# First layer of a two-layer backbone: the slab steps of the next mixer's shift and scale move behind the routers, the placement and the token table

## The chip, the cores and the metric

The kernel runs on one core of a Trainium2 chip. A core has five engines, each with an instruction stream of its own: TensorE (PE; its weight loads are shown as PEld), VectorE (DVE), ScalarE (ACT), GpSimd (POOL) and SyncE (SP, which here only issues transfers). They meet through semaphores; transfers run on 16 DMA engines. The metric is the device time of one execution in microseconds (us), the median over several runs.

## The reference

Two trunk layers work on 1024 tokens of 1024 channels. Layer 0 mixes tokens by a Fourier transform, layer 1 by a short gated convolution; each is followed by a mixture of 16 experts, of which every token takes two:

```python
sh1, sc1, g1, sh2, sc2, g2 = jnp.split((silu_c @ w_ada[i] + b_ada[i])[:, None, :], 6, axis=-1)
hx = _rmsnorm(x, norm_mix[i]) * (1 + sc1) + sh1
yx = mixer(hx)                       # Fourier in layer 0, convolution in layer 1
x = x + g1 * yx
hx = _rmsnorm(x, norm_ffn[i]) * (1 + sc2) + sh2
x = x + g2 * _moe(hx)                # sigmoid router, best group of 4, top 2 experts in it
```

`sh1` and `sc1` of layer 1 do not depend on the tokens, only on `c` and the first 2048 columns of `w_ada[1]`. They can be worked out at any time before layer 1 begins.

## The kernel before

**Stages of a layer.** The mixer's output is added to the tokens, normalised and scaled by DVE (`hidden`), turned by PE (`hidden_transposed(m)`, eight tiles of 128 tokens), copied out of PSUM by ACT (`HTM`) and multiplied with the router's weights (`router(m)`, L1945). ACT makes sigmoids of the scores in two lots, of tiles 0 to 5 and of 6 and 7; DVE picks the experts (`route_tokens(0)`, then `(1)`) and writes `BOTH`. PE counts the tokens of each expert (L2009), DVE turns the counts into numbers of slots (`NSLOT`), and PE works out places from them (L2011 to L2017). From the places DVE makes one-hot tables (`SLOTTOK`, `ROWHOT`, in two halves; `SLOTW`). PE multiplies them to the token table (L2028, 16 products in two halves of 8, semaphore `table_mm`) and to the table of weights (L2033). DVE copies the token table into `TOKI` (L1478), POOL gathers the tokens of slot 0 by it (`XG`, L662), and, when those have landed, the tokens of slot 1. Then come some 23 expert slots of 128 tokens (gate and up products, L2061; down product, L2075 and L2081).

**The slab steps.** The shift and scale of layer 1's mixer are worked out by PE in layer 0, in eight steps `mixer_slab(k)` (L1760). Each has four matmuls (eight records in the profile) of one slab of `w_ada[1]`, 128 x 2048 numbers, 1 MB, against a strip of `SC`, and adds to bank 1 of PSUM. SP loads the slabs. Slabs 0 to 5 have places of their own; slabs 6 and 7 come into the places of 2 and 3, so that their loads wait on SP for steps 2 and 3 (`slab_used`), and steps 6 and 7 wait for both loads. ACT copies bank 1 into `MIXER` after step 7 (`mixer_ready`), and PE waits for this copy before it turns the tokens of slot 0 into banks 0 and 1.

**What else hangs on the slab steps.** Slabs 4 and 5 lie where ACT writes the rounded weights of the first expert, so that ACT waits for step 5 first:

```python
if layer == 0:
    act.wait_ge(slab_used, 6)
for i in range(PIECES):
    nc.scalar.activation(piece_of(WH[0], i), raw_piece(place_of(layer, 0), i), ACT.Copy).then_inc(w_high, 1)
```

DVE subtracts these pieces from the raw weights (`weights_low`, L1453). In layer 0 it does pieces 0 and 1 ahead of its wait for the token table and pieces 2 and 3 after `routed`, the last semaphore of routing. `SCZ`, the strips that all eight slab steps read, lies where pieces 2 and 3 are written.

**Spare matmuls.** `keep_running(n, b)` (L1743) issues n matmuls of constants into a bank that nobody reads (two records each). They stand at places where PE would wait.

**Order.** Every engine's order is written out by hand; nothing is planned at run time except the choice of expert by slot. SP's stream is in order too: behind the load of slab 7 stands its wait for the stored hidden rows (`h_written`), then the first down weights (`load_down(0, 0)`), then a wait for the first gather and the loads of the third expert.

Of the kernel before, what the change touches and what calls it, by code (L numbers as in the profile page):

```python
# [25 lines left out]
NT = SEQ // P  # L26
NC = D // P
# [100 lines left out]
def backbone(nc, x, c, w_ada, b_ada, norm_mix, norm_ffn, fourier_w_out, conv_w_in, conv_w, conv_w_out,  # L128
# [6 lines left out]
    def sem(name):  # L135
        return top.enter_context(nc.semaphore(name))
# [173 lines left out]
    def bank(i, n=1):  # L310
        return PS[:, i:i + n, :].rearrange("p b n -> p (b n)")
# [24 lines left out]
    sc_strips, slab_used, mixer_ready = sem("sc_strips"), sem("slab_used"), sem("mixer_ready")  # L336
# [39 lines left out]
    def piece_of(t, i):  # L376

        return t[:, :, 2 * i:2 * i + 2, :].rearrange("p j c f -> p j (c f)")
# [5 lines left out]
    def place_of(layer, e):  # L384

        return (e + 1 - layer) % 3

    def slab_place(k):

        return k if k < 6 else k - 4  # L390
# [9 lines left out]
    def raw_piece(at, i):  # L400

        return RAW3[:, ds(at, 1), :, 2 * i:2 * i + 2, :].rearrange("p r j c f -> p (r j) (c f)")
# [729 lines left out]
    def _(dve):  # L1132
# [178 lines left out]
        for layer in range(2):  # L1311
# [138 lines left out]
            def weights_low(s, par, e, pieces=range(PIECES)):  # L1450
                for i in pieces:
                    dve.wait_ge(w_high, s * PIECES + (b * PIECES + i + 1))
                    V.tensor_tensor(piece_of(WL[par], i), raw_piece(e, i), piece_of(WH[par], i).bitcast(f32),  # L1453
                                    ALU.subtract).then_inc(w_low, 1)
# [64 lines left out]
            def first_xt_low(k):  # L1519
                half = slice(k * (NC // 2), (k + 1) * (NC // 2))  # L1520
                dve.wait_ge(xt_act, b + layer + k + 1)
                V.tensor_tensor(XTL[:, half].rearrange("p c n -> p (c n)"), bank(k),
                                XTH[:, half].rearrange("p c n -> p (c n)").bitcast(f32),
                                ALU.subtract).then_inc(xt_dve, 1)
# [76 lines left out]
                    ending(i + 1, used)  # L1601

            dve.wait_ge(routed, layer + 1)
            weights_low(0, 0, place_of(layer, 0), (2, 3) if layer == 0 else (0, 1, 2))
            first_xt_low(0)
            if layer:
# [130 lines left out]
    def _(pe):  # L1737
        T = nc.tensor

        def keep_running(n, b=1):  # L1740

            for i in range(n):
                T.matmul(bank(b), ones, K[:, 0:BANK], start=True, stop=True)  # L1743
# [7 lines left out]
        def mixer_slab(k):  # L1751

            i = slab_place(k)
            pe.wait_ge(slab_in[i // 2], 32 * (1 + k // 6))
            if k == 0:
                pe.wait_ge(sc_strips, 1)
                pe.wait_ge(pair_read, 4)
            for j in range(4):
                strip = slice(j * STRIP, (j + 1) * STRIP)
                ins = T.matmul(bank(1)[strip, :], SCZ[:, k, :], SLAB[i][:, j * BANK:(j + 1) * BANK],  # L1760
                               start=k == 0, stop=k == NC - 1, tile_position=(0, j * STRIP))
            ins.then_inc(slab_used, 1)
# [171 lines left out]
        for layer in range(2):  # L1934
            n0, b0 = layer * NT, layer * MAX_SLOTS

            def router(m):
                pe.wait_ge(small_in, 32)
                pe.wait_ge(hT_ready, n0 + m + 1)
                if m == 0 and layer == 0:  # L1940
                    pe.wait_ge(row_evac, 4)
                b = 6 if m < ROUTED[1][0] else 7
                at = (m if b == 6 else m - ROUTED[1][0]) * COPIES * EXPERTS
                for ch in range(NC):
                    ins = T.matmul(bank(b)[:, at:at + COPIES * EXPERTS], HTM[m % 2][:, ch, :],  # L1945
                                   RW[:, ch, None, :].to_broadcast([P, COPIES, EXPERTS]),
                                   start=ch == 0, stop=ch == NC - 1)
                ins.then_inc(router_mm, 1)

            def hidden_transposed(m):  # L1950
                if m == 0:
                    if layer:
                        pe.wait_ge(row_evac, 8)
                    pe.wait_ge(q_evac, 4)
                elif layer:
                    pe.wait_ge(hT_ready, n0 + m)
                elif m >= 2:
                    pe.wait_ge(hT_ready, n0 + m - 1)
                pe.wait_ge(h_ready, n0 + m + 1)
                for ch in range(NC):  # L1960
                    ins = T.transpose(bank(tile_bank(layer, m), 2)[:, ch * P:(ch + 1) * P], channels(h_tile(layer, m), ch),
                                      ident)
                ins.then_inc(h_tr, 1)
# [7 lines left out]
            hidden_transposed(0)  # L1971
            for m in range(4):
                hidden_transposed(m + 1)
                if layer == 0 and m == 3:
                    mixer_slab(0)
                    mixer_slab(1)
                router(m)
            if layer:
                conv_out(NT - 1)
# [2 lines left out]
            if layer:  # L1982
                hidden_transposed(6)
                router(5)
            else:
                router(5)
                hidden_transposed(6)
                mixer_slab(2)
            router(6)
            if layer:  # L1990
                keep_running(1)
            hidden_transposed(7)
            if layer:
                keep_running(1)
            if layer == 0:
                mixer_slab(3)
            router(7)
            both = BOTH[:].rearrange("p m e -> p (m e)")
            spare = 1 if layer else 3
            if layer == 0:  # L2000
                mixer_slab(4)
                mixer_slab(5)
            keep_running(4 if layer else 3, spare)
            pe.wait_ge(rounded, layer + 1)
            pe.wait_ge(scores_ready, 2 * layer + 2)
            pe.wait_ge(mask_ready, 2 * layer + 2)
# [10 lines left out]
            T.matmul(bank(7)[:, END_AT:END_AT + EXPERTS], n_slots, K[0:EXPERTS, C_END:C_END + EXPERTS],  # L2017
                     start=True, stop=True)
            if layer == 0:
                mixer_slab(6)  # L2020
                mixer_slab(7)
            keep_running(3 if layer else 2, spare)
            for a in range(TOP * NT):
                if a == NT:
                    keep_running(1, 4)
                if a % NT == 0:
                    pe.wait_ge(hot_ready, 4 * layer + 2 * (a // NT) + 2)
                ins = T.matmul(bank(5)[:, 0:COLS], ROWHOT[:, a, :], SLOTTOK[:, a], start=a == 0, stop=a == TOP * NT - 1)  # L2028
            ins.then_inc(table_mm, 1)
            keep_running(1, 4)  # L2030
            pe.wait_ge(weight_hot, 2 * (layer + 1))
            for a in range(TOP * NT):
                ins = T.matmul(bank(6)[:, 0:2 * COLS], ROWHOT[:, a, :], SLOTW[:, a].rearrange("p k s -> p (k s)"),  # L2033
# [211 lines left out]
```

## Time and profile before

| what | value |
|---|---|
| median of 3 runs | 1141.29 us (1141.02 to 1144.49) |
| profiled execution, first to last instruction | 1140.4 us |
| instructions of it | 14901 |
| mean granted TensorE clock of it | 0.984 |

The profiled execution has no other time than its span, which is 0.9 us under the median; what lies around the span is taken to be this 0.9. In the rows, L1760 is line 1760 of the kernel. An engine's row in a timeline is: start, length, engine, line, operation, output<-input, count, and in brackets the idle time before it and what ended that. Neighbouring instructions of one kind are merged, and the matmuls' ends are modelled, so that a row may reach a little into the next. A granted clock of 1.00 is 2.4 GHz, 0.50 is 1.2 GHz.

### The profile page before, as it was taken

The numbers are of one execution on the slowest core, as the hardware profiler recorded it, in microseconds if no ns is written. First come the engines' busy times: TensorE is split into PE (matmuls) and PEld (weight loads), VectorE is DVE, ScalarE is ACT, GpSimd is POOL, SyncE is SP. The second block draws the span as 40 slices with busy tenths as digits, with TensorE's granted clock in tenths as the row PEclk, the third lists the DMA queues.
The fourth block names the chain that finished last, engine by engine and source line by source line (L and its number), as shares of the span: only waits on it lengthen the run. The fifth ranks groups of instructions, "written<-read, shape, count | busy, mean of one in ns | idle before, by whom it ended". The sixth has DMA issues, their size and how long they took to land.

```text
span 1140.4 us, 14901 instructions
## 1 busy us (share of the span) xinstructions
PE 1079.8 (95%) x4743; PEld 791.4 (69%) x4743; DVE 790.9 (69%) x962; ACT 474.8 (42%) x671; POOL 171.8 (15%) x131
## 2 busy tenths in 40 slices
PE   4999999899999999889999999999999899999994
PEld 2554447577777776368888888878888577777772
DVE  5886997888888887266344344545474878888892
ACT  5211134366666664461111111133132366666661
POOL 2101021123322322100000000000000122332331
PEclk9989999999999999899999999999999999999998
DMA  9877749587989974613732233304132798999852
GB/s 367 314 281 297 275 171 410 221 279 208 300 285 278 359 228 123 214 54 127 276 111 97 72 127 129 110 20 182 56 134 109 276 372 267 322 355 288 268 134 47
DMA packets 81437, 243.61 MB, mean 214 GB/s; under 512 B 9440, under 2 KB 34232, under 8 KB 72124
## 3 DMA queue, kind: packets, MB, share of 16 engines
q1 hardware_dynamic: 62436, 188.88, 44.0%
q0 software_dynamic: 17344, 48.30, 16.5%
q10 hardware_dynamic: 1560, 5.26, 1.2%
q8 instruction: 45, 0.74, 0.3%
q14 instruction: 52, 0.43, 0.1%
HBM read 216.19 MB, written 40.89 MB: 225 GB/s over the span
## 4 chain that ended last, share of the span: by engine, by line
PE 78%; DVE 10%; DMA 5%; issue 3%; ACT 2%; POOL 0%; POOLq 0%; DVEq 0%; PEldq 0%; ACTq 0%
PE PS L2061 21%; PE PS L1930 8%; PE PS L2075 7%; PE PS L2195 7%; PE PS L2196 7%; PE PS L2199 7%; PE PS L2081 6%; PE PS L1743 3%; PE PS L2042 3%; DVE ACC L1197 3%; PE PS L1781 3%; DMA XG<-h_dram,TOKI 2%; DMA WAE<-in_w_ada_dram 2%; PE PS L1945 1%; DMA SLAB<-in_w_ada_dram 1%
## 5 line engine op out<-in xcount | busy, mean ns | idle before, releaser
L1453 DVE TENSOR_TENSOR WL<-RAW,WH 128x1024 fp32r<-128x1024 f32 x184 | 216.5, 1218 | 2.9 <-ACT WH L947 2.9
L947 ACT ACTIVATE WH<-RAW 128x1024 fp32r x176 | 176.4, 1053 | 33.4 <-issue 21.7
L2061 PE MATMUL PS<-WH,XTH 128*128 128x512 f32 x368 | 147.1, 400 | 2.6 <-issue 1.4
L2061 PE MATMUL PS<-WH,XTL 128*128 128x512 f32 x368 | 144.0, 391 | 0.0
L2195 PE MATMUL PS<-HTH,WINH 128*128 128x512 f32 x368 | 143.3, 389 | 0.3 <-DVE WINL L1638 0.3
L2061 PE MATMUL PS<-WL,XTH 128*128 128x512 f32 x368 | 143.5, 390 | 0.0
L2196 PE MATMUL PS<-HTL,WINH 128*128 128x512 f32 x368 | 143.2, 389 | 0.0
L2199 PE MATMUL PS<-HTH,WINL 128*128 128x512 f32 x368 | 113.3, 389 | 0.0
L2075 PE MATMUL PS<-WDR,HETF 128*128 x184 | 87.0, 595 | 2.3 <-ACT HETF L951 2.3
L1543 DVE SCALAR_TENSOR_TENSOR YO<-PS,WOF,ROWS 128x1024 f32<-128x1024 f32 x46 | 59.0, 1284 | 36.5 <-PE PS L2081 31.2
L2061 PEld LDWEIGHTS PS<-WH,XTH 128*128 128x128 f32 x368 | 69.2, 188 | 18.6 <-ACT XTH L938 2.8
L1197 DVE SCALAR_TENSOR_TENSOR ACC<-WA,SC,ACC 128x1024 f32<-128x1024 f32 (+1 forms) x56 | 71.8, 1282 | 12.4 <-DMA WA<-in_w_ada_dram 9.0
L2195 PEld LDWEIGHTS PS<-HTH,WINH 128*128 128x128 f32 x368 | 69.0, 188 | 15.1 <-DVE WINL L1638 0.7
L2061 PEld LDWEIGHTS PS<-WH,XTL 128*128 128x128 f32 x368 | 69.1, 188 | 14.7
L2196 PEld LDWEIGHTS PS<-HTL,WINH 128*128 128x128 f32 x368 | 69.1, 188 | 14.4
L2199 PEld LDWEIGHTS PS<-HTH,WINL 128*128 128x128 f32 x368 | 69.1, 188 | 14.3
L2061 PEld LDWEIGHTS PS<-WL,XTH 128*128 128x128 f32 x368 | 69.2, 188 | 13.2
L662 POOL DMA_INDIRECT XG<-h_dram,TOKI x46 | 53.0, 1152 | 160.7 <-PE PS L2042 95.2
L1039 ACT ACTIVATE WINH<-WINR 128x1024 fp32r<-128x1024 f32 x24 | 25.4, 1060 | 121.8 <-DMA WINR<-in_conv_w_in_dram 116.6
L1638 DVE TENSOR_TENSOR WINL<-WINR,WINH 128x1024 fp32r<-128x1024 f32 x24 | 29.3, 1222 | 57.0 <-ACT WINH L1039 56.9
L1528 DVE TENSOR_TENSOR XTL<-PS,XTH 128x1024 fp32r<-128x1024 f32 x44 | 53.9, 1224 | 20.9 <-ACT XTH L932 20.7
L652 POOL DMA_DIRECT2D out_dram<-X x8 | 4.3, 542 | 400.5 <-DVE X L1272 400.5
(253 smaller groups left out, 1804.1 us busy)
## 6 DMA issues: line engine op xcount, KB each, us to landing
RAW<-in_moe_w_gate_dram SPq DMA_DIRECT2D x32, 1024.0 KB
RAW<-in_moe_w_up_dram SPq DMA_DIRECT2D x32, 1024.0 KB
WDR<-in_moe_w_down_dram SPq DMA_DIRECT2D x32, 1024.0 KB
WA<-in_w_ada_dram SPq DMA_DIRECT2D x28, 1024.0 KB, 7.8
WAE<-in_w_ada_dram SPq DMA_DIRECT2D x12, 1024.0 KB, 9.1
WINR<-in_conv_w_in_dram SPq DMA_DIRECT2D x24, 512.0 KB, 3.7
SLAB<-in_w_ada_dram SPq DMA_DIRECT2D x8, 1024.0 KB, 12.2
X<-x_dram SPq DMA_DIRECT2D x16, 512.0 KB, 5.6
```

The source lines that it names most:

```text
L947: nc.scalar.activation(piece_of(WH[par], i), raw_piece(at, i), ACT.Copy).then_inc(w_high, 1)
L1197: ins = V.scalar_tensor_tensor(out=dst, in0=WA_ALL[par][:, k, :], scalar=SC[:, at:at + 1], in1=dst, op0=ALU.mult, op1=ALU.add)
L1453: V.tensor_tensor(piece_of(WL[par], i), raw_piece(e, i), piece_of(WH[par], i).bitcast(f32), ALU.subtract).then_inc(w_low, 1)
L1528: V.tensor_tensor(XTL[:].rearrange("p c n -> p (c n)"), bank(0, 2), XTH[:].rearrange("p c n -> p (c n)").bitcast(f32), ALU.subtract).then_ ...
L1543: V.scalar_tensor_tensor(out=YO[par][:], in0=bank(4, 2), scalar=WOF[:, ds(s, 1)], in1=G2, op0=ALU.mult, op1=ALU.mult).then_inc(yo_ready, 1)
L1930: ins = T.matmul(bank(b + h), z[m % 2][:, ch, :], w[:, ch, h * BANK:(h + 1) * BANK], start=ch == 0 and i == 0, stop=ch == NC - 1 and i == 2)
L2061: ins = T.matmul(bank(2), x[:, ch, :], w[par][:, :, ch, :], start=ch == 0 and i == 0, stop=ch == NC - 1 and i == 2)
L2075: T.matmul(bank(4 + h), HETF[:], W[:, h * BANK:(h + 1) * BANK], start=True, stop=False)
L2081: ins = T.matmul(bank(4 + h), x[:], w[:, h * BANK:(h + 1) * BANK], start=False, stop=i == 2)
L2195: T.matmul(bank(b), WINH[par][:, ch, :], HTH[:, ch, cols], start=ch == 0, stop=False)
L2196: T.matmul(bank(b), WINH[par][:, ch, :], HTL[:, ch, cols], start=False, stop=False)
L2199: ins = T.matmul(bank(b), WINL[par][:, ch, :], HTH[:, ch, cols], start=False, stop=ch == NC - 1)
```

## The change

In layer 0 alone, the slab steps change their places in PE's order. Steps 0 and 1 stood between `hidden_transposed(4)` and `router(3)`, step 2 ahead of `router(6)`, step 3 ahead of `router(7)`, 4 and 5 behind `router(7)`, 6 and 7 between the placement and the token table. Now 0 to 3 stand behind `router(7)`, 4 and 5 between placement and token table, 6 and 7 behind the token table. Four spare matmuls go: one of three ahead of the count, one of two ahead of the token table, the one between its halves and the one behind it. DVE gets a wait for all eight steps before it writes pieces 2 and 3, which lie over `SCZ`.

```diff
             dve.wait_ge(routed, layer + 1)
+            if layer == 0:
+                dve.wait_ge(slab_used, NC)
             weights_low(0, 0, place_of(layer, 0), (2, 3) if layer == 0 else (0, 1, 2))
...
                 hidden_transposed(m + 1)
-                if layer == 0 and m == 3:
-                    mixer_slab(0)
-                    mixer_slab(1)
                 router(m)
...
                 hidden_transposed(6)
-                mixer_slab(2)
             router(6)
...
-            if layer == 0:
-                mixer_slab(3)
             router(7)
...
             if layer == 0:
-                mixer_slab(4)
-                mixer_slab(5)
-            keep_running(4 if layer else 3, spare)
+                for k in range(4):
+                    mixer_slab(k)
+            keep_running(4 if layer else 2, spare)
...
             if layer == 0:
-                mixer_slab(6)
-                mixer_slab(7)
-            keep_running(3 if layer else 2, spare)
+                mixer_slab(4)
+                mixer_slab(5)
+            keep_running(3 if layer else 1, spare)
             for a in range(TOP * NT):
-                if a == NT:
+                if a == NT and layer:
                     keep_running(1, 4)
...
             ins.then_inc(table_mm, 1)
-            keep_running(1, 4)
+            if layer == 0:
+                mixer_slab(6)
+                mixer_slab(7)
+            else:
+                keep_running(1, 4)
```

## Rows read from the trace of the kernel before

**Rows 1.** The page: its head, and PE's part of the busy times.

```profile
span 1140.4 us, 14901 instructions
...
PE 1079.8 (95%) x4743; PEld 791.4 (69%) x4743; DVE 790.9 (69%) x962; ACT 474.8 (42%) x671; POOL 171.8 (15%) x131
```

**Rows 2.** The chain that ended last, 160 to 240 us: start, length, link.

```profile
193.12 11.45 DMA SLAB<-in_w_ada_dram
...
204.62 3.22 PE PS L1760 x16
...
211.85 0.81 PE PS L2028 x8
...
212.69 0.26 DVE TOKI L1478
...
213.82 4.38 DMA XG<-h_dram,TOKI
...
218.98 8.57 DMA XG<-h_dram,TOKI
```

**Rows 3.** The same chain in the expert slots.

```profile
241.10 5.46 PE PS L2061 x24
...
250.76 5.48 PE PS L2061 x24
```

**Rows 4.** Timeline of PE, 165 to 235 us.

```profile
178.14 1.92 PE L1760 MATMUL PS<-SLAB,SCZ 128*32 128x512 f32 x16
180.61 1.98 PE L1945 MATMUL PS<-RW,HTM 128*128 128x80 f32 x16 [0.55 <-ACT HTM L853]
...
193.27 1.98 PE L1945 MATMUL PS<-RW,HTM 128*128 128x80 f32 x16 [0.21 <-ACT HTM L853]
195.19 1.92 PE L1760 MATMUL PS<-SLAB,SCZ 128*32 128x512 f32 x16
...
201.06 0.54 PE L2009 MATMUL PS<-K,BOTH 128*16 128x1 f32 x16 [1.17 <-DVE BOTH L1422]
...
202.84 0.29 PE L2017 MATMUL PS<-K,NSLOT 16*128 16x16 f32 x2
...
215.40 1.96 PE L1743 MATMUL PS<-K 128*128 128x512 f32 x4
...
227.60 1.16 PE L2042 MATMUL PS<-K,XG 128*128 128x128 f32 x8 [0.97 <-DMA XG<-h_dram,TOKI]
```

**Rows 5.** Stretches: length, busy time (count) of PE, PEld, DVE, ACT, POOL, clock, DMA share, GB/s.

```profile
199.90:204.60 4.70, 2.07 (x28) 1.96 (x28) 3.76 (x19) 1.25 (x2) 0.00 (x0) 1.00 1.00 411
205.10:208.50 3.40, 3.40 (x17) 0.86 (x10) 3.37 (x5) 0.60 (x1) 0.00 (x0) 0.50 0.06 25
...
911.30:913.40 2.10, 0.00 (x0) 0.00 (x0) 1.96 (x3) 0.35 (x1) 0.00 (x0) 1.00 1.01 415
913.50:920.00 6.50, 6.02 (x27) 4.29 (x28) 3.83 (x5) 4.83 (x7) 0.99 (x1) 1.00 1.01 417
```

**Rows 6.** Timeline of DVE, 160 to 245 us.

```profile
207.54 1.22 DVE L1471 TENSOR_TENSOR ROWHOT<-TINY,K 128x1024 fp32r<-128x1024 f32 x1
...
209.27 2.36 DVE L1453 TENSOR_TENSOR WL<-RAW,WH 128x1024 fp32r<-128x1024 f32 x2
212.69 0.25 DVE L1478 TENSOR_SCALAR TOKI<-PS,K 128x31 uint32<-128x31 f32 x1 [1.06 <-PE PS L2028]
...
216.50 2.36 DVE L1453 TENSOR_TENSOR WL<-RAW,WH 128x1024 fp32r<-128x1024 f32 x2
```

**Rows 7.** Timeline of ACT, same stretch.

```profile
197.26 3.90 ACT L922 ACTIVATE WH<-RAW 128x1024 fp32r<-128x1024 f32 x4 [1.77 <-PE PS L1760]
```

**Rows 8.** Timeline of SP's issues, 165 to 235 us.

```profile
189.02 4.43 SPq L513 DMA_DIRECT2D SLAB<-in_w_ada_dram  x2
199.73 0.38 SPq L508 DMA_DIRECT2D WDR<-in_moe_w_down_dram  x1
```

**Rows 9.** The slab loads, all eight, issue to landing.

```profile
DMA to landing us min/median/max: 4.7/12.2/20.8
```

## Prediction

> **What bounds the kernel now.** I read the page first: the span is 1140.4 us and PE is busy in 95% of it [rows 1]. So PE's order decides most of the time, and the question is whether the moved steps stand on the path or beside it. The chain of waits answers that for the first layer's routing. The reader is to see that here it leaves PE: it goes through a transfer, the load of slab 7 (issued at 193.12, 11.45 us to landing), then the slab matmuls of steps 6 and 7 (204.62, 3.22 us), the token table, `TOKI` on DVE at 212.69, and the two gathers one after the other [rows 2]. From the second gather on the chain is PE's again: slot follows slot, 241.10 to 250.76, 9.66 us each [rows 3]. No code behind this point changes, so what comes earlier or later there comes out at the end. The timelines of PE, DVE, ACT and SP then show who would be next, and the stretches by window what PE's clock did.
>
> **Slabs 0 to 3 leave the routers: 0.** Steps 0 and 1 run at 178.14 for 1.92, to 180.06; the router behind them starts only at 180.61, after idling 0.55 for ACT's copy `HTM`. The router behind step 3 idles 0.21 for its copy, and that behind step 2 does the same [rows 4]. The slabs filled time in which PE would have waited for ACT; without them it waits longer, and the routers start when they did. The cover that goes is a busy PE: it now stands still for about 2.4 us, 178.2 to 180.6, and twice for some 1.2 (step's 1.0 and the 0.21). What that can do to the clock is rival B.
>
> **Four slabs and two spares behind the last router: 0, by a small margin.** Two slabs take 1.92 [rows 4]. Four from 195.19 take 3.84, and two spares 1.96 (215.40, four records) [rows 4]: 195.19 + 5.80 = 200.99. The count cannot start before DVE has written `BOTH`, 201.06. Whatever this filling takes beyond that moves the count, one for one; the rows allow 0.1.
>
> **Slabs 4 and 5 and one spare ahead of the table: 0.** The products of the places end at 202.84 + 0.29 = 203.1 [rows 4]. Two slabs take 1.92, a spare 0.98: 206.0. The first half of the table needs DVE's first `ROWHOT`, which ends before the second starts at 207.54, and one takes 1.22 [rows 6]. At half speed the 2.9 become 5.8, to 208.9, still in time for what follows (below). Behind step 5 waits ACT: its four pieces started at 197.26 and took 3.90 [rows 7]; now they start at 205.1, and pieces 0 and 1 are ready at 206.1 and 207.1. DVE takes them up at 209.27 [rows 6]. If step 5 came after 208.2, DVE would stall there, with `TOKI` queued behind it; 3 us of margin.
>
> **Slabs 6 and 7 leave the front of the table: a gain of 1.06.** The table's halves follow `ROWHOT`: the second half starts when the second `ROWHOT` ends, 207.54 + 1.22 = 208.76 [rows 6], and takes 0.81 [rows 2]: 209.6, or 210.4 at half speed. Before it was 212.66, so the table is 2.3 to 3.1 earlier. But that isn't what `TOKI` gains. In front of `TOKI` DVE has `weights_low` of pieces 0 and 1, 209.27 + 2.36 = 211.63, and then it idled 1.06 for PE [rows 6]. This idle time is all that can go: `TOKI` starts at 211.63 in place of 212.69. DVE is late next. Both bounds of the table lie ahead of 211.63, so neither changes it.
>
> **What hangs on `TOKI`: it all moves by 1.06.** POOL's gather started 1.13 after `TOKI` and landed 4.38 later; the second started 0.78 after that landing and took 8.57 [rows 2]. PE idled 0.97 for it, at 227.60 [rows 4]. SP's loads of the third expert wait for the first gather too, and share the DMA engines with the second; they move with it. I take both transfers unchanged.
>
> **Slabs 6 and 7 behind the table: 0.** They start at 209.6 to 210.4 and take 1.92, or 3.22 at half speed as before [rows 2]: 211.5 to 213.6. Then come the sixteen products of the weights (two halves of 0.81, so 1.6) and two spares, 1.96: 215.1 to 217.2. The tokens of slot 0 land at 213.82 + 4.38 - 1.06 = 217.1 [rows 2]. ACT's copy into `MIXER`, for which PE waits there, runs beside the products. DVE's added wait stands where it was at 216.50 [rows 6], now 215.4; `weights_low` of pieces 2 and 3 and the first slot's `XTL` queue behind it, and PE's first gate and up products wait for those. All eight slabs are done 1.8 us before, at the least.
>
> **SP's queue.** The load of slab 6 waits for step 2, that of 7 for step 3: with 0.96 a slab these end at 198.1 and 199.0; before, the two issues stood at 189.02 to 193.45 [rows 8]. Behind them on SP stands the first down load, which was issued at 199.73 [rows 8], after the stored hidden rows: it moves by nothing or a few tenths. Landing: the fastest slab took 4.7 from its issue, the slowest 20.8 [rows 9], so 203.7 to 219.8 for the last. I take some 207: the queue was full until 204.6 at 411 GB/s and nearly empty after 205 [rows 5], and 3.1 MB (two slabs and the down load) at that rate take 7.7 us from 199.0. It is needed at 209.6, and costs nothing up to about 212.6 (217.1 less 1.92, 1.6 and 1.96 is 211.6; the idle 0.97 ahead of the second gather's tokens comes to that). Beyond that, rival C.
>
> **The clock between.** The fall to 0.50 at 205.10 to 208.50 came after a stretch, 199.90 to 204.60, with PE busy in 2.07 of 4.70 [rows 5]. In the new order that stretch holds two slabs and a spare more, so it should stay at 1.00. That is worth nothing further, as DVE sets `TOKI`.
>
> **Sum.** 1140.4 - 1.06 = 1139.3 for the span; with the 0.9 that the median of the runs lies above it, 1140.2 us. A difference under 0.3%, 3.4 us, can't be told from no change here.
>
> **The rivals.** *A, the forecast*, -1.06: 1140.2.
>
> *B, the clock falls among the routers.* PE now stands still for 2.4 us at 178.2, with 1.2 us holes at 188 and 192. If the clock goes to 1.2 GHz for one stretch as long as that of [rows 5], 3.4 us, PE loses half of it, 1.7, and the routers up to 5 and so the first scores and DVE's whole row of small operations come 1.7 later: 1140.2 + 1.7 = 1141.9. Against it: at 911.30 PE stood still for all of 2.10 and the clock was 1.00 before and behind it [rows 5]. For it: the hole here is longer, and the fall at 205 came after a stretch that was only half empty. The row at 911 is the nearest, hence the smaller chance, but close. The Trainium skill (TensorE: Matmul & The Clock Gate, Part 1: The HAM clock gate) says that the monitor behind the clock runs free of the kernel's start, so that the same kernel meets its falls at other places from run to run. No row of one execution can show that; by this rule B would hold in some executions and A in others, and the median would be either 1140.2 or 1141.9 or lie between.
>
> *C, late slabs: the other side.* Slabs 6 and 7 are loaded some 6 to 10 us later than before. If they land after 212.6, PE stands at step 6 with the weights' products and slot 0 queued behind it, and each further us is lost. At the slowest load seen, 219.8, that is 7.2: 1147.4, slower by 0.5%. It takes a landing after 217.1 to be measurably slower. Against it: the DMA engines empty at 205 [rows 5]. For it: the median load took 12.2, which would be 211.2, near the edge [rows 9].
>
> *D, the gain is eaten by the second gather.* It took 8.57 beside loads of 3 MB, the first 4.38 [rows 2]. If the moved traffic adds 1 to 2 us to either: 1141.2 to 1142.2.
>
> **How the numbers follow.** A 0.50, B 0.36, D 0.07, C 0.04, something unseen 0.03. The time predicted is A's, 1140.2. A to D without C's far end span 1140.2 to 1142.2; the three runs before spread over 3.5 us with two within 0.3, and DVE's idle time is good to a few tenths, so the range is 1139.1 to 1142.7. Outside 0.3% lie only C's upper half and half of the unseen on the slow side, and the rest of it on the fast: faster 0.03, same 0.93, slower 0.04.
>
> **What the profile after would show.** `TOKI` on DVE directly behind `weights_low`, without idle time, at about 211.6 (A) or 213.3 (B). The chain without a slab load. The routers of tiles 3, 6 and 7 waiting 2.4 and 1.2 for ACT. The window 205 to 208.5 at 1.00. The first gather 1.06 earlier, the slots behind it unchanged at 9.66. I would be wrong if DVE idled ahead of the first expert's pieces (step 5 late), if the count waited for slabs, if PE idled at step 6 for a load, or if a new stretch at 0.50 stood ahead of the first sigmoids.

## The result, and the profile after

The changed kernel took 1148.01 us in the median of 6 runs (1146.16 to 1154.40), the kernel before 1141.15 (6 runs, 1140.81 to 1144.49): a ratio of 1.006, with a 95% interval of 1.0043 to 1.0077. It is slower by some 6.9 us, where 1140.2 was forecast. The profiled execution is the fastest of the six, 1146.16, with a span 4.0 us longer than before [rows 1]. The explanation below is made against that one first, and then against the medians. Slots are counted from 0 in each layer.

**The page.** PE does 2.7 us less work, with eight matmuls and eight weight loads fewer, and the span is longer all the same. What is added is time in which PE does nothing (a hole, in what follows), or does the same work at half speed. The last line is one of the two queues that the page calls instruction queues (packets, MB, share of the engines).

```profile
span 1144.4 us, 14885 instructions
...
PE 1077.1 (94%) x4735; PEld 790.5 (69%) x4735; DVE 791.3 (69%) x962; ACT 474.8 (41%) x671; POOL 179.5 (16%) x131
...
q8 instruction: 45, 0.74, 0.3%
```

**The routing.** The timeline of PE (start, length, instruction; in brackets the idle time ahead of it and what ended it) answers to [rows 4]:

```profile
179.07 2.85 PE L1947 MATMUL PS<-RW,HTM 128*128 128x80 f32 x16 [3.60 <-ACT HTM L853]
...
195.25 3.64 PE L1762 MATMUL PS<-SLAB,SCZ 128*32 128x512 f32 x32
198.82 1.98 PE L1745 MATMUL PS<-K 128*128 128x512 f32 x4
201.13 0.54 PE L2005 MATMUL PS<-K,BOTH 128*16 128x1 f32 x16 [0.33 <-DVE BOTH L1422]
...
203.13 2.97 PE L1762 MATMUL PS<-SLAB,SCZ 128*32 128x512 f32 x16
...
207.42 1.13 PE L2024 MATMUL PS<-SLOTTOK,ROWHOT 128*128 128x32 f32 x8
208.89 1.06 PE L2024 MATMUL PS<-SLOTTOK,ROWHOT 128*128 128x32 f32 x8 [0.34 <-DVE ROWHOT L1471]
209.89 1.92 PE L1762 MATMUL PS<-SLAB,SCZ 128*32 128x512 f32 x16
...
217.26 1.13 PE L2042 MATMUL PS<-K,XG 128*128 128x128 f32 x8 [0.96 <-DMA XG<-h_dram,TOKI]
...
226.68 1.16 PE L2042 MATMUL PS<-K,XG 128*128 128x128 f32 x8 [1.15 <-DMA XG<-h_dram,TOKI]
```

and that of DVE to [rows 6]:

```profile
209.36 2.35 DVE L1453 TENSOR_TENSOR WL<-RAW,WH 128x1024 fp32r<-128x1024 f32 x2
211.63 0.24 DVE L1478 TENSOR_SCALAR TOKI<-PS,K 128x31 uint32<-128x31 f32 x1
```

The places came out as forecast. Four slabs and two spares fit behind the last router: the count still waits for DVE's `BOTH`, 0.33. The table's second half waits for `ROWHOT`, not for slabs. Steps 6 and 7 follow it without a wait. On DVE `TOKI` stands at 211.63, straight behind `weights_low`, to the hundredth the place that the prediction gave it. The chain of waits no longer passes through a slab load; the two gathers are in it, 4.37 and 8.73 long against 4.38 and 8.57 [rows 2]:

```profile
212.75 4.37 DMA XG<-h_dram,TOKI
...
217.91 8.73 DMA XG<-h_dram,TOKI
```

On SP, slabs 6 and 7 are issued at 198.09 and the down load 0.27 earlier than before [rows 8], which is 1.26 later if counted from the first hidden tile (below); the issues, with their count at the end:

```profile
198.09 1.19 SPq L513 DMA_DIRECT2D SLAB<-in_w_ada_dram  x2
199.46 0.38 SPq L508 DMA_DIRECT2D WDR<-in_moe_w_down_dram  x1
```

Of the eight loads the slowest took 20.3 from issue to landing, about as before [rows 9], and none was waited for:

```profile
DMA to landing us min/median/max: 4.7/8.7/20.3
```

**But 211.63 was reached by accident.** In this execution everything ahead of the routers ran 1.5 us earlier. DVE's first hidden tile stands at 147.90 in the trace before and at 146.37 in the one after; the first scores on ACT (`SMALL`) stand at 190.73 and 190.80. The first of these on the timeline of DVE, in the kernel after:

```profile
146.37 1.22 DVE L1331 TENSOR_TENSOR H<-XS,ROWS 128x1024 f32<-128x1024 f32 x1
```

and the second on that of ACT:

```profile
190.80 0.25 ACT L868 ACTIVATE SMALL<-PS 128x96 f32<-128x96 f32 x1
```

So the routers took 44.43 in place of 42.83, 1.60 longer. From `SMALL` to `TOKI` it is 20.83 in place of 21.96, 1.13 shorter. The first number is rival B, the second has the size of the gain that the prediction worked out (1.06); whether the move of slabs 6 and 7 brings it is asked in E1 and E8. Together `TOKI` is 0.47 later, counted from the first hidden tile. The stretches of the clock (length; busy time and count of PE, PEld, DVE, ACT, POOL; granted clock; DMA share; GB/s) show B in the first row, and in the last a fall where the prediction had said that the clock should stay at 1.00:

```profile
180.00:183.40 3.40, 3.40 (x18) 3.40 (x18) 3.23 (x4) 0.00 (x0) 0.00 (x0) 0.50 1.02 425
199.90:203.80 3.90, 3.58 (x39) 2.32 (x41) 3.07 (x16) 0.00 (x0) 0.00 (x0) 1.00 1.00 418
203.90:207.30 3.40, 3.40 (x14) 0.72 (x6) 3.19 (x9) 1.08 (x2) 0.00 (x0) 0.50 0.97 396
```

PE idled 3.60 ahead of the router at 179.07, and from 180.0 on it worked at half speed, though it was busy in all of that stretch.

**Where the 4.0 us are.** At the first slots the kernel after still leads: slot 1 starts at 226.68 against 227.60 [rows 4], slot 18 at 390.89 against 392.26. In slot 18 it loses the lead and more. The chain there, in the kernel after:

```profile
391.06 0.45 PE PS L2042 x4
391.50 1.71 issue
393.21 0.71 PE PS L2042 x4
393.92 0.18 issue
394.10 2.90 PE PS L2075 x4
```

Four of the eight transposes of the tokens run, then PE stands still for 1.71 us, and "issue" says that it waited for nothing the profile shows: no tile, no transfer, no semaphore. Then the down matmuls take 2.90 in place of 1.72, since the clock falls behind the hole:

```profile
391.50:393.20 1.70, 0.00 (x1) 0.00 (x0) 1.38 (x2) 0.00 (x0) 0.31 (x1) 1.00 1.02 415
395.00:398.40 3.40, 3.40 (x7) 1.99 (x6) 1.23 (x1) 2.00 (x2) 0.81 (x1) 0.50 0.96 274
```

The slot takes 13.74 us in place of 9.69, 4.05 more, and the lead of 1.37 is a lag of 2.68. Just before, at 391.01, one of the DMA queues starts a packet that carries instructions and no data. Among the queues, in the stretch 390.8 to 393.3:

```profile
q8 instruction: 1, 0.02, 2.4%
```

That queue moved 45 packets and 0.74 MB in the whole execution, some 16 KB each. The code of this slot is the same in both kernels. What differs is its position: eight matmuls and eight weight loads, 16 instructions by the page, are gone from PE's program ahead of it, while the counts of DVE and ACT are as before. From slot 14 of a layer on each pair of slots stands behind a conditional jump, and slot 18 is the first of its pair. The kernel before has no hole here, though a packet of the same queue starts at 393.28 in its slot 18 too, and though its DMA engines are as full (a share of 0.97 from 392.3 to 394.0):

```profile
392.26 1.05 PE L2042 MATMUL PS<-K,XG 128*128 128x128 f32 x8
393.15 1.88 PE L2075 MATMUL PS<-WDR,HETF 128*128 x4
```

The Trainium skill (Runtime: NRT & Kernel Launch, Instruction fetch mechanics) says that an engine's program is streamed in pieces of 16 KiB, and that a jump whose target lies outside the pieces at hand makes the engine wait for a fetch. The packet and the hole agree with it, and so does the time between them: PE resumes at 393.21, 2.20 after the packet's start. In the five other traces of the experiments with such a hole it is 2.20 (E1), 2.35 (E5), 2.52 (E2), 2.47 (E4) and 2.47 (E8), while the holes themselves are 1.39 to 2.49 long. That the hole is this fetch is inferred from the two standing together; no run shows what PE waits for. It costs 1.71 us here, and 4.05 with the clock behind it. The rest, up to the 4.0 of the span (slot 18 leaves a lag of 2.68, the last slot starts 3.58 late), came for the most part in layer 1's slots 13 to 17 in pieces of 0.1 to 0.6 and wasn't followed further.

### The profile page after: what moved, and what is told of

The parts are those of the page before. It is cut to its first block, busy times and chain, and to the rows that moved or that the text cites. A ratio compares the mean times of both kernels' runs of the same rounds, so it can differ in the third digit from the quotient of the medians.

```text
span 1144.4 us, 14885 instructions
## 1 busy us (share of the span) xinstructions
PE 1077.1 (94%) x4735; PEld 790.5 (69%) x4735; DVE 791.3 (69%) x962; ACT 474.8 (41%) x671; POOL 179.5 (16%) x131
## 4 chain that ended last, share of the span: by engine, by line
PE 77%; DVE 11%; DMA 4%; issue 4%; ACT 2%; POOL 0%; POOLq 0%; DVEq 0%; PEldq 0%; ACTq 0%
PE PS L2061 21%; PE PS L1932 8%; PE PS L2075 7%; PE PS L2195 7%; PE PS L2196 7%; PE PS L2199 7%; PE PS L2081 6%; PE PS L2042 3%; DVE ACC L1197 3%; PE PS L1745 3%; PE PS L1783 3%; DMA XG<-h_dram,TOKI 2%; DMA WAE<-in_w_ada_dram 2%; PE PS L1947 1%; ACT SQ L752 1%
```

## The experiments

Four explanations were weighed, one against the other: that PE's shorter program puts the end of a piece into slot 18 (length); that the new places of the slab steps cost by themselves (places); that the holes among the routers make the clock fall, rival B (holes); that with fewer spares the clock falls longer around the table (spares). The first session shared one set of runs of the kernel before (median 1142.39), the second another (1142.62), the third a third (1141.96).

### E1: the kernel before with the four spares left out, and the slabs where they were

```
-            keep_running(4 if layer else 3, spare)
+            keep_running(4 if layer else 2, spare)
...
-            keep_running(3 if layer else 2, spare)
+            keep_running(3 if layer else 1, spare)
...
-                if a == NT:
+                if a == NT and layer:
...
-            keep_running(1, 4)
+            if layer:
+                keep_running(1, 4)
```

> The kernel before with the four spare matmuls taken out and nothing else changed; all slab steps stay where they were. Theory 1 (PE's program gets 16 instructions shorter, so that behind a jump in the expert slots the next piece of the program is missing and PE stands still with nothing to wait for): the same loss as in the change, 1144 to 1149 us, with PE standing still for about 1.7 us in the middle of slot 18's transposes of layer 0 and a fall of the clock behind it. Theory 2 (the new places of the slab steps cost the time): 1140.0 to 1141.2, as spares ahead of and inside the token table go and TokI can gain at most its 1.06 us; no stall in the slots.

1146.26 (10 runs), ratio 1.0035 [1.0023, 1.0048]. Not one slab is moved, and 3.9 us are lost, of the 6.9 that the whole change lost (3.5 when it was measured again, E5). The hole is at the same place of the program:

```profile
391.33 0.61 PE L2043 MATMUL PS<-K,XG 128*128 128x128 f32 x4
393.66 0.71 PE L2043 MATMUL PS<-K,XG 128*128 128x128 f32 x4 [1.72 <-issue]
```

Slot 18 took 12.12, 2.43 more, here without a fall of the clock. So the four spares, for which the prediction had no term, carry this part of the loss. The trace shows a second thing. Slabs 6 and 7 still stand in front of the table here, and PE waits 1.33 for the load of slab 7; with the spares gone DVE goes from `weights_low` to `TOKI` without idle time all the same:

```profile
207.53 2.35 DVE L1453 TENSOR_TENSOR WL<-RAW,WH 128x1024 fp32r<-128x1024 f32 x2
209.80 0.24 DVE L1478 TENSOR_SCALAR TOKI<-PS,K 128x31 uint32<-128x31 f32 x1
```

From `SMALL` to `TOKI` it is 20.81, as in the kernel after (20.83), and from the first hidden tile 63.64.

### E2: the kernel after, with four spares put into the holes of the routers

```
             if k == 0:
                 pe.wait_ge(sc_strips, 1)
-                pe.wait_ge(pair_read, 4)
...
                 hidden_transposed(m + 1)
+                if layer == 0 and m == 3:
+                    pe.wait_ge(pair_read, 4)
+                    keep_running(2)
                 router(m)
...
                 hidden_transposed(6)
+                keep_running(1)
             router(6)
...
-            if layer:
-                keep_running(1)
+            keep_running(1)
             router(7)
```

> The kernel after with four spare matmuls put into the holes that the slabs left among the routers (two ahead of the router of tile 3, one each ahead of those of tiles 6 and 7). PE's program is as long again as before. Theory 1: 1140.1 us (1141.15 less 1.06), no stall in slot 18, no fall of the clock among the routers. Theory 2 (places of the slab steps): 1145 to 1149, with the loss wherever the slab steps or their loads meet something. Theory 3 (the clock's fall among the routers costs the time): 1140.1 as well, but the next kernel must then stay slow.

1142.98 (11 runs), ratio 0.9996 [0.998, 1.0012]: the loss is gone within the noise, with all slab steps in their new places. That ends the explanation by places. It fills the holes and restores the length at once, so it doesn't part those two. Its timelines show the forecast place of `TOKI` without the fall among the routers. PE:

```profile
177.92 1.88 PE L1745 MATMUL PS<-K 128*128 128x512 f32 x4
180.13 1.98 PE L1946 MATMUL PS<-RW,HTM 128*128 128x80 f32 x16 [0.33 <-ACT HTM L853]
```

and DVE:

```profile
208.78 2.35 DVE L1453 TENSOR_TENSOR WL<-RAW,WH 128x1024 fp32r<-128x1024 f32 x2
211.05 0.24 DVE L1478 TENSOR_SCALAR TOKI<-PS,K 128x31 uint32<-128x31 f32 x1
```

The routers took 42.81 (42.83 before), and `TOKI` came 63.62 after the first hidden tile in place of 64.79: 1.17 earlier, where 1.06 was forecast. But E1, with no slab moved, has 63.64. The profiled execution is this kernel's longest, 1150.16: here the clock fell later, and for long,

```profile
208.40:222.00 13.60, 13.60 (x51) 8.41 (x52) 8.56 (x17) 0.73 (x2) 2.06 (x2) 0.50 0.46 156
```

which made slot 0 start 9.61 behind `TOKI` in place of 5.65; and a hole of 2.49 "issue" stands ahead of slot 16, again with an instruction packet at its start (374.94). So a hole of this kind can come in single executions of a program of the old length too.

### E3 and E4: four one-column matmuls behind the weights' table, in the kernel after and in the kernel before

```
             ins.then_inc(weight_mm, 1)
+            if layer == 0:
+                for i in range(4):
+                    T.matmul(bank(4)[:, 0:1], ones, K[:, 0:1], start=True, stop=True)
             keep_running(2, 4)
```

> The kernel after with four matmuls of one column behind the table of weights, where PE waits for the first gather; PE's program from there on lies where it lay before, and the holes among the routers stay empty. Theory 1: 1140.1 to 1141.9 (the upper end if the clock falls among the routers, 1.7 us), no stall in slot 18. Theory 2 and theory 3: 1145 to 1149, as in the change.

> The kernel before with four matmuls of one column at that same place, 0.6 us of work in a wait; PE's program behind it lies 16 instructions later. Theory 1: the time moves though nothing on the path does. Counted from the stall seen in slot 18 in steps of one fetched piece of 16384 bytes (256 instructions), the jump into slot 16 of layer 1 would now land 4 instructions ahead of a piece's end: 1143 to 1149 with a stall there. Theory 2 and 3: 1141.2, no change.

E3, with its length restored, has no hole in slot 18, and its profiled execution took 1141.47, level with the kernel before. But its median is 1153.42 (6 runs; 1150.09 without the longest), ratio 1.0099 [1.0064, 1.0135]: by the medians the explanation by length alone fails here. The five other runs took 1146.53 to 1158.84 at a mean granted clock of 0.966 to 0.977, against 0.986 in the profiled one, which points at the clock; no trace shows where. E3 has the empty holes among the routers, and its trace has the fall there at 180.0 to 183.4.

E4, the kernel before made longer by 16 instructions, took 1148.64 (4 runs), 1.0052 [1.0033, 1.0071]. Slot 18 has no hole, and another one opens, in layer 1's slot 16:

```profile
1064.23 1.04 PE L2045 MATMUL PS<-K,XG 128*128 128x128 f32 x8
1066.66 1.98 PE L2078 MATMUL PS<-WDR,HETF 128*128 x4 [1.39 <-issue]
```

That slot took 11.33, 1.66 more, which is far from all of the 6.2 in the median. Length moves the hole; E4's median holds more than the hole. Some of it stands ahead of slot 0, which starts 7.72 behind `TOKI` in place of 5.65: the four matmuls and the spares behind them run at half speed there, from 215.7 on.

### E5 and E6: the kernel after once more, and with its length restored at the start of PE's program

```
+        pe.wait_ge(odd_in[0], 16)
+        for i in range(4):
+            T.matmul(bank(3)[:, 0:1], TB[:, 0:P], TB[:, 0:1], start=True, stop=True)
         for t in range(4):
```

> The kernel after once more, unchanged, to have a second trace of it beside new runs of the kernel before. Theory 1 (PE's shorter program; a piece of it is missing behind a jump in slot 18): 1145 to 1149 us, with PE standing still in the transposes of layer 0's slot 18 again, at the same instruction. If that stall is absent and the time is as long, theory 1 falls for the greater part, and the falls of the clock behind the token table, which ran from 208 to 222 us in the kernel with the spares in the holes, are next in line.

> The kernel after with four matmuls of one column at PE's very start, where it stands still until 15 us; from there on PE's program lies where it lay before, and nothing else is added. Theory 1: 1140.1 to 1142.5, no stall in slot 18. Theory 2 (the new places of the slab steps cost the time) or theory 4 (the missing spares let the clock fall around the token table): 1146 to 1149 as in the change.

E5: 1146.08 (10 runs), 1.0043 [1.0022, 1.0064]: the same kernel is slower by 3.5 us here, where the first runs had 6.9. Slot 18 has its hole again, 2.00 us, and took 12.41:

```profile
392.82 0.61 PE L2042 MATMUL PS<-K,XG 128*128 128x128 f32 x4
395.43 0.71 PE L2042 MATMUL PS<-K,XG 128*128 128x128 f32 x4 [2.00 <-issue]
```

E6: 1144.33 (10 runs), 1.0021 [0.9995, 1.0046], above the 1140.1 to 1142.5 that were expected; the hole is gone:

```profile
391.86 1.05 PE L2045 MATMUL PS<-K,XG 128*128 128x128 f32 x8
392.75 1.88 PE L2078 MATMUL PS<-WDR,HETF 128*128 x4
```

The median is 1.75 us lower with four matmuls of one column each, more than 100 us ahead of anything the change touches. The two intervals overlap, so the medians alone don't settle that; the hole and the 2.7 us that its slot is longer are in one trace and not in the other. The four leave the holes of the routers as they are, and the same fall is there in both traces; in E6's,

```profile
180.60:184.10 3.50, 3.50 (x20) 3.50 (x19) 3.33 (x4) 0.14 (x1) 0.00 (x0) 0.51 1.02 424
```

cost the routers 1.6 us again (44.41 from the first hidden tile to `SMALL`), and 3.2 in E5, where it lasted from 179.5 to 186.4. So the traces show two causes, the stop in slot 18 (2.72 and 4.05 us with all that follows in the slot) and the fall behind the holes of the routers (3.2 and 1.6). In these medians they are 1.75 (E5 to E6) and 1.71 (E6 against the kernel before), and neither is clear of the noise.

### E7 and E8: the same four matmuls at the start of E1 and of the kernel before

> The kernel before without its four spares and with the same four matmuls of one column at PE's start: the partner of the first run of this series, of which it differs by those alone. Theory 1: 1140 to 1142.5, against 1146.3 without them, no stall in slot 18. Theory 4 (missing spares let the clock fall): 1145 to 1147, no change by the four.

> The kernel before with the four matmuls of one column at PE's start: everything behind lies 16 instructions later, nothing else changes. Theory 1: the time moves with the place alone; with the same four behind the table of weights it was 1148.6, and if the place did that it is 1145 to 1149 here too. Theory 4: 1142.4, as before.

E7: 1145.27 (10 runs), 1.0017 [1.0001, 1.0034], with no hole in slot 18; E1 without the four was at 1.0035, with an interval that overlaps this one. Expected were 1140 to 1142.5. E8: 1144.59 (10 runs), 1.0015 [1.0002, 1.0029]. Work far off the path makes the kernel before slower, and its trace shows a hole at the same place as in E4:

```profile
1059.52 1.04 PE L2045 MATMUL PS<-K,XG 128*128 128x128 f32 x8
1062.57 1.98 PE L2078 MATMUL PS<-WDR,HETF 128*128 x4 [2.01 <-issue]
```

Slot 16 took 11.95, 2.28 more, and the median rose by 1.97. Of the 3.0 us by which its span is longer than before [rows 1], this slot alone holds 2.28. It is the plainest run of the study: nothing in E8 differs from the kernel before but four matmuls of one column.

It also bears on the gain of 1.06. All slabs and spares are in their old places here, the clock falls among the routers as in the kernel after (44.42 from the first hidden tile to `SMALL`), and slab 7 is there when PE comes to it. PE's slabs 6 and 7 and DVE's row:

```profile
204.30 1.92 PE L1760 MATMUL PS<-SLAB,SCZ 128*32 128x512 f32 x16
```

```profile
210.52 2.35 DVE L1453 TENSOR_TENSOR WL<-RAW,WH 128x1024 fp32r<-128x1024 f32 x2
212.79 0.24 DVE L1478 TENSOR_SCALAR TOKI<-PS,K 128x31 uint32<-128x31 f32 x1
```

From `SMALL` to `TOKI` it is 20.79, and in E4 as well. Of the five traces with slabs 6 and 7 in front of the table (before, E1, E4, E7, E8), only the one before has DVE idle ahead of `TOKI`.

### E9, E10, E11: versions meant to keep the gain

E9 is the kernel after with four spares: two ahead of router 3, one in the middle of the table, one behind slabs 6 and 7. E10 is E9 with DVE's `weights_low` of pieces 0 and 1 moved behind `TOKI`'s group; E11 is E2 with the same move.

```
(E9, E10)
+                if layer == 0 and m == 3:
+                    pe.wait_ge(pair_read, 4)
+                    keep_running(2)
...
-                if a == NT and layer:
+                if a == NT:
...
-            else:
-                keep_running(1, 4)
+            keep_running(1, 4)
(E10, E11)
-            if layer == 0:
-                weights_low(0, 0, place_of(layer, 0), (0, 1))
             dve.wait_ge(table_mm, layer + 1)
...
             if layer == 0:
+                weights_low(0, 0, place_of(layer, 0), (0, 1))
                 dve.wait_ge(slab_used, NC)
```

> The kernel after with four spares put back where the traces showed the clock falling: two in the hole ahead of the router of tile 3, one between the halves of the token table, one behind steps 6 and 7. PE's program from there on lies where it lay before. If the three causes found are the whole of it (the missing piece of program in slot 18, 2.4 to 4.0 us; the fall of the clock among the routers, 1.6 to 3.2; longer falls around the token table, 0 to 4), the loss is gone and the gain that was forecast is left: 1141.1 to 1141.8 against 1142.4 for the kernel before, TokI 1.1 us earlier counted from the first hidden tile, no stall in slot 18. If something of the slab steps' new places costs time by itself: 1143 or more.

> The same with DVE's first two weights_low pieces moved behind routed, so that TokI waits for the token table alone. TokI some 2.5 us earlier than in the kernel before, counted from the first hidden tile; but XTL of slot 0 then queues behind four weights_low pieces, so that of the further 1.6 us at most 1.2 reach the slots: 1140.0 to 1141.5. The slots' program is not moved on PE. A rival: DVE is the bound of this stretch and nothing is left of it, the same time as the run before.

> The kernel with the spares in all three holes among the routers (the second run of the first series) and the same order on DVE. Around the token table it has no more spares than the change, so that the long falls of the clock there can still come: 1140 in runs without such a fall, up to 1145 with it, median 1141.5 to 1143. If it is as fast as the run before, the falls around the table were not worth spares.

E9: 1141.82 (12 runs), 0.9998 [0.9981, 1.0014]. E10: 1142.26 (12 runs), 1.0008 [0.9994, 1.0022]. E11: 1142.27 (12 runs), 1.0004 [0.9992, 1.0016]. None beats the kernel before. In E9's trace `TOKI` comes 67.54 after the first hidden tile, 2.75 later than before where 1.1 earlier was expected, with a fall from 190.6 to 200.9. In E10 `TOKI` does come earlier, 62.35 after the first hidden tile (64.79 before), and slot 0 then starts 6.21 behind it in place of 5.65. In E11 it is 62.83, but a fall from 208.2 to 221.9 put slot 0 10.45 behind it. A microsecond or two won in the routing is of the size of what one fall of the clock takes (1.6 to 3.2 among the routers), and most traces have their falls at places of their own.

## Why the prediction was wrong

**The step that failed** is in its first part: "No code behind this point changes, so what comes earlier or later there comes out at the end." The code there is the same, but not its position in PE's program, and the position decides in which slot PE stops. The four spares that go had no term in the sum; in E1 alone their removal costs 3.9 us in the median, with a hole of 1.72 in slot 18. The hole in slot 18 is in all three traces of programs that are 16 instructions short (after, E1, E5: 1.71, 1.72, 2.00; its slot 4.05, 2.43 and 2.72 longer) and in none of the ten of other lengths; the one in layer 1's slot 16 is in both traces of programs that are 16 longer (E4, E8) and in none of the eleven others. With the length restored the median is lower by 1.75 in the new order (E5 to E6) and by about 2 in the old one (E1 to E7, 0.0018), each within the noise. No rival had it, and "something unseen" had a chance of 0.03.

**Slabs 0 to 3 leave the routers: 0, cover lost to rival B.** B was the true case, with the price that was given: 1.60 measured in the profiled execution, 1.7 forecast. The hole it comes from was larger than the 2.4 that were read: 3.60 ahead of router 3, as PE came to it earlier. All four traces in which the holes are empty have the fall (after, E3, E5, E6; 1.6, 1.6, 3.2, 1.6), none of the four in which spares fill the largest one (E2, E9, E10, E11) has it there, and of the five with the slabs in it two do (E4 and E8, from 181.5 on; in E8 PE still idled 1.74 ahead of router 3). E9, whose smaller holes stay empty, has a fall further on, from 190.6 to 200.9; E10, with the same order on PE, has none among the routers. So an empty hole makes the fall likely, and work in it doesn't exclude it. B's chance of 0.36 was too small: the row at 911.30, where PE stood still for 2.10 and the clock stayed at 1.00 [rows 5], was taken as the nearest, and it misled: behind the same wait the clock fell in E4 (from 918.8) and E5 (from 920.2), while PE was at work again. PE idled 3.60 ahead of router 3 here and 2.26 in E6, and the clock fell behind either. E5, the same kernel, has its falls at 179.5 to 186.4 and 210.3 to 217.1, where the profile after has 180.0 to 183.4 and 203.9 to 207.3; this agrees with what the Trainium skill says in TensorE: Matmul & The Clock Gate, Part 1: The HAM clock gate, that the monitor runs free of the kernel's start, so that its transitions come at other points from run to run.

**The clock between 205 and 208.5 at 1.00** was wrong in the profiled execution: it fell at 203.9, though the stretch ahead of it had PE busy in 3.58 of 3.90. It cost `TOKI` nothing, since DVE sets it there.

**Four slabs and two spares, slabs 4 and 5, slabs 6 and 7 behind the table: 0** held, each at its place. **Slabs 6 and 7 leave the front of the table: 1.06** came out in number, 1.13 from `SMALL` to `TOKI` in the kernel after, but the term was mis-read. It is a wait of one execution, the one profiled before, in which slab 7 was late and the clock fell behind it. With slabs 6 and 7 in their old places E1, E4 and E8 take 20.81, 20.79 and 20.79 for the same stretch, so the move isn't shown to bring anything that the old order can't reach. **What hangs on `TOKI` moves with it** held for the gathers in the kernel after (the second took 0.16 longer, far less than rival D's 1 to 2). Rival C did not occur: no slab was waited for.

**The sum** in the profiled execution, against the trace before: 1.5 earlier at the start of the chain, 1.6 for B, 1.1 gained up to `TOKI`, 4.05 for slot 18, and some 1 in small pieces: -1.5 + 1.6 - 1.1 + 4.05 + 1 = 4.0 (rounded). The 0.9 that the forecast added for what lies around the span is 1.8 in the runs that give both (1146.16 against 1144.4), so the profiled execution before took some 1142.2, 1.0 above the median of its kernel. In the medians the parts can't be told apart: the loss itself was 6.9 in one set of runs and 3.5 in another.

**What stays open.** E3's runs without a trace, 5 to 17 us longer than its profiled one; why the packet comes just as PE needs it and not ahead of time, and why one slot has the hole at a given length and another has not; how much of the remaining loss is holes and how much spares. E7, which has the routers filled and lacks only the spares, still lies at 1.0017; E2, which lacks the same spares around the table, at 0.9996; in their traces `TOKI` comes 64.41 and 63.62 after the first hidden tile.

## What to carry to other kernels

Work that only fills time on an engine was not free to remove here: it held the clock up, and it held the program behind it in place. After any change of the number of instructions, look through the slots that did not change for idle time put down to "issue" with an instruction packet beside it, and if there is one, move it by a few one-column matmuls at the start of the program before judging the change, and look again, since E8 opened another hole that way. A packet alone is no sign: in the kernel before one starts in slot 18 and PE goes on. A wait that one trace shows should be looked for in a second trace before it is counted as a gain. And compare two traces from a common event ahead of the change, not by absolute times: 211.63 looked like a confirmed forecast, and a shift of 1.5 us lay under it.

## What the runs showed of the hardware

A stop of PE beside an instruction packet took 1.4 to 2.5 us by itself (1.39, 1.71, 1.72, 2.00, 2.01, 2.49 in six traces) and made its slot 1.7 to 4.05 longer, with the restart and, in one of them, a fall of the clock behind it. In all six PE resumed 2.20 to 2.52 after the packet's start. Sixteen instructions, beside 4743 matmuls and as many loads, moved the stop from one slot to another; E2 shows one, in slot 16, in a program of the old length too.

In two places of the kernel after the clock fell behind a hole, not in it: PE idled up to 179.07 and was at half speed from 180.0; it idled up to 393.21 and was at half speed from 395.0. In both cases it was busy again when the fall came, and the fall took the time from work that had nothing to do with the hole. A third fall, at 203.9, came behind no hole of that size: PE had been busy in 3.58 of the 3.90 us ahead of it.
